# Gathers and scatters of whole 64-row blocks in an expert layer, instead of 16, 32, 48 or 64 rows

## The chip, the cores and the metric

The program runs on one core of one Trainium2 chip. The core has a matrix engine (TensorE, PE), a vector engine (VectorE, DVE), an activation engine (ScalarE, ACT), a general engine (GpSimd, POOL) and a queue engine (SyncE, SP), each with its own instruction stream, and sixteen DMA engines that move data between the device memory and the core's on-chip memory. PE, DVE, ACT, POOL and SP meet only through semaphores. The metric is the device time of one execution in microseconds, lower is better. Before the change the median of three runs was 1665.07 us (1664.3 to 1665.49).

## The reference, cut to what matters

The model has two decoder layers for 512 tokens of width 1024. Layer 0 is a state-space and recurrent mixer, layer 1 a latent attention; after each comes a mixture of 64 experts. Each token picks one group of eight experts and two experts in it, so there are 1024 assignments (token, expert) in each layer, sorted by expert. Cut to the expert part:

```python
e_flat = expert_id.reshape(-1)                 # 1024 assignments
order = jnp.argsort(e_flat)
tok_sorted = tok_flat[order]
x_disp = jnp.zeros((n_rows, dm), h.dtype).at[dest].set(hf[tok_sorted])      # gather rows by expert
def expert_block(args):
    xb, e = args
    return (jax.nn.silu(xb @ w1[e]) * (xb @ w3[e])) @ w2[e]
y_disp = lax.map(expert_block, ...)
out = jnp.zeros((n_tok, dm), h.dtype).at[tok_sorted].add(g_sorted[:, None] * y_disp[dest])
```

A row is 1024 float32, 4096 bytes. For the inputs that the reference sets up, its routing gives every expert between 1 and 61 assignments, 16 on average. Of the 128 blocks of both layers 73 have at most 16 rows, 46 have 17 to 32, 8 have 33 to 48, and one has 61.

## The kernel before, in words

An expert has a block of 64 row places, and two experts are one pair, so a layer's expert part is a loop over 32 pairs. For each pair six weight matrices of 1 MB each are loaded by SP (two up matrices and one down matrix for each of the two experts; `up_weights_load`, L1536, and `down_weights_load`, L1541) into one of three sets of buffers. PE transposes the 128 gathered rows (L1387), multiplies by the up weights (L1397), transposes the hidden values (L1406) and multiplies by the down weights (L1417). ACT and DVE empty PE's accumulators. Each engine's loop is written out in order, with semaphore waits; there is no scheduler. A buffer set is free for new weights when PE is done with the pair three places back, so SP's loads run up to three pairs ahead.

POOL moves the rows. For each pair it gathers the rows of the pair two places ahead from `hrow` in device memory (L1341) and scatters the results of the present pair to `ytok` (L1353), each by two indirect DMAs, one for each expert. The index of a place that holds no row lies beyond the bound (`bounds_check`), so that no row is moved for it. The first two pairs of a layer are gathered ahead of the loop, whole blocks of 64 (L1331). Within the loop the number of places that a DMA asks for is the expert's count rounded up to 16, 32, 48 or 64: DVE writes that quarter for each of the 64 experts into the tensor `used` (L1298 to L1302), and POOL reads the number into a register (L1362) and takes one of four branches (L1364), of which each holds a DMA of another size.

After the last pair the combine step of the layer loads `ytok` again (SP, L1691) and adds the rows to the tokens (DVE, L1700), once every scatter has landed. Each DMA raises its semaphore by 16; `s_xi` counts gathers, `s_yst` scatters, and `glink_at` is a helper that makes POOL wait for its own copy of the indices.

Of the kernel before, what the change touches and what calls it, by code (L numbers as in the profile page):

```python
# [7 lines left out]
I32 = mybir.dt.int32  # L8
ALU = mybir.AluOpType
# [19 lines left out]
NE = NG * EG  # L29
DE = 256  # L30
FC = DE // P
CAP = 64
QUART = CAP // 4
OVMAX = 2 * T // CAP - 1
NBLK = NE + OVMAX + 1
PAIR = 2 * CAP
# [8 lines left out]
NOROW = 8 * T  # L45
# [27 lines left out]
def hybrid_decoder(nc, a, out):  # L73
    ctx = ExitStack()
    with ctx:
        def sb(name, shape, dt=F32):
            return ctx.enter_context(nc.sbuf_tensor(name, shape, dt))

        def sem(name):
            return ctx.enter_context(nc.semaphore(name))  # L80
# [11 lines left out]
        blkidx = sb("blkidx", [P, 2, NBLK], I32)  # L92
        icol = sb("icol", [P, 8], I32)
        ovi = sb("ovi", [P, 17], I32)
        used = sb("used", [1, NE], I32)
        ps = ctx.enter_context(nc.psum_tensor("ps", [P, 8, 512], F32))

        ident = con[:, C_ID:C_ID + P]
# [48 lines left out]
        def vlink(ins):  # L147
            chain["v"] += 1
            ins.then_inc(s_v, 1)
            nc.vector.wait_ge(s_v, chain["v"])  # L150
# [16 lines left out]
        V, S, G, TE = nc.vector, nc.scalar, nc.gpsimd, nc.tensor  # L167
# [382 lines left out]
        def ts(o, p, s1, op1, s2=None, op2=None):  # L550
            if s2 is None:
                vlink(V.tensor_scalar(o, p, s1, None, op1))
            else:
                vlink(V.tensor_scalar(o, p, s1, s2, op1, op2))

        def stt(o, p, s, q, op1, op2):
            vlink(V.scalar_tensor_tensor(o, p, s, q, op1, op2))
# [250 lines left out]
        rows = [r1[:, 2560:6144], r3[:, 0:3584]]  # L808
# [318 lines left out]
        R2 = extra[:, 3072:4096]  # L1127
# [42 lines left out]
        s_dst = sem("s_dst")  # L1170
# [71 lines left out]
        def route_vector(l):  # L1242
# [24 lines left out]
            cnt = ps[:, 5, 0:NE]  # L1267
# [25 lines left out]
            tg, tab = R[0:CAP, 128:128 + NBLK], ps[0:CAP, 6, 0:NBLK]  # L1293
            V.wait_ge(s_hp, l + 1)
            ts(tg, tab, float(T - NOROW), ALU.is_ge, -float(T), ALU.mult)
            V.scalar_tensor_tensor(blkidx[0:CAP, 0, :], tab, float(NOROW), tg, ALU.add, ALU.add).then_inc(s_dst, 1)  # L1296
            V.tensor_scalar(blkidx[0:CAP, 1, :], tab, float(NOROW), None, ALU.add)
            quarters_ = R2[0:1, 0:NE]  # L1298
            ts(quarters_, cnt[0:1, :], float(QUART), ALU.is_gt)
            for j in range(2, CAP // QUART):  # L1300
                stt(quarters_, cnt[0:1, :], float(QUART * j), quarters_, ALU.is_gt, ALU.add)
            V.tensor_copy(used[:, :], quarters_).then_inc(s_dst, 1)  # L1302

            V.wait_ge(s_re, 2 * l + 2)
            vlink(V.reduce_sum(pg, t8e, AX.X))
# [29 lines left out]
        def ex_gather(l, p, j):  # L1335

            G.wait_ge(ml["s_xtp"][l], p - 1)
            G.sem_inc(s_gate2, 1)
            glink_at(G.tensor_copy(icol[0:CAP, 2 * j:2 * j + 2], blkidx[0:CAP, 0, bass.ds(2 * p, 2)]), s_ic[l][0], p - 1)
            def rows(g, n):  # L1340
                G.indirect_dma_start(xin[j][CAP * g:CAP * g + n, :], None, hrow[l],  # L1341
                                     bass.IndirectOffsetOnAxis(ap=icol[0:n, 2 * j + g:2 * j + g + 1], axis=0),
                                     bounds_check=T - 1, oob_is_err=False).then_inc(s_xi[l][j], 16)
            for g in range(2):
                quarters(2 * p + g, g, rows)

        def ex_scatter(l, p, j):

            G.wait_ge(ml["s_ye"][l], 2 * p + 2)
            G.sem_inc(s_gate2, 1)  # L1350
            glink_at(G.tensor_copy(icol[0:CAP, 4 + 2 * j:6 + 2 * j], blkidx[0:CAP, 1, bass.ds(2 * p, 2)]), s_ic[l][1], p + 1)  # L1351
            def rows(g, n):
                G.indirect_dma_start(ytok[l],  # L1353
                                     bass.IndirectOffsetOnAxis(ap=icol[0:n, 4 + 2 * j + g:5 + 2 * j + g], axis=0),
                                     yo[j][CAP * g:CAP * g + n, :], None, bounds_check=2 * T - 1, oob_is_err=False)\
                    .then_inc(s_yst[l][j], 16)
            for g in range(2):
                quarters(2 * p + g, g, rows)

        def quarters(e, g, rows):  # L1360

            n = G.value_load(used[0:1, bass.ds(e, 1)], min_val=0, max_val=CAP // QUART - 1)  # L1362
            for q in range(CAP // QUART):
                with G.If(n == q):  # L1364
                    rows(g, QUART * (q + 1))

        def glink_at(ins, s, n):
            ins.then_inc(s, 1)
            G.wait_ge(s, n)
            G.sem_inc(s_gate2, 1)  # L1370
# [104 lines left out]
        def moe_gpsimd(l):  # L1475
            G.wait_ge(s_hst, 64 * l + 16 * TC)
            G.wait_ge(s_dst, 2 * l + 1)
            first_gather(l, 0)
            first_gather(l, 1)
            G.wait_ge(s_dst, 2 * l + 2)  # L1480

            def two(i, last):
                for j in range(2):
                    p = 2 * i + j
                    if not last:
                        ex_gather(l, p + 2, j)
                    ex_scatter(l, p, j)
            with G.Fori(0, NPAIR // 2 - 1) as i:
                two(i, False)
            two(NPAIR // 2 - 1, True)  # L1490
# [343 lines left out]
        @block.vector  # L1834
        def _(v):
            v.memset(eps, EPS)
            vlink(v.memset(halfpi, math.pi / 2))
            v.nop().then_inc(s_eps, 1)
            for c in range(TC):
                norm_rows(0, c)  # L1840
            even_vector_rates()
            norm_vector(0, range(TC))
            v.wait_ge(s_con, 16)
            even_vector()
            for l in range(2):
                route_vector(l)
                moe_vector(l)
                for j in range(2):
                    v.wait_ge(s_yst[l][j], 8 * NE)
                extra_vector(l)  # L1850
                combine_vector(l)
                if l == 0:
                    for c in range(TC):
                        norm_rows(2, c)
                barrier(v, 1 + l)
                if l == 0:
                    norm_vector(2, range(TC))
                    v.wait_ge(s_pos2, 80)
                    odd_vector()
# [66 lines left out]
```

## Time and profile before

| what | us |
|---|---|
| median of three runs | 1665.07 |
| the profiled execution | 1663.6 |
| its span in the profile | 1661.2 |
| PE busy | 1337.5 (81%) |
| DVE, ACT busy | 474.4 (29%), 286.4 (17%) |
| POOL busy | 321.0 (19%) |

The profiled execution is 1.5 us under the median. The span starts with the first instruction and ends with the last; 2.4 us of the profiled execution lie around it. In the rows below "busy" leaves out register, branch and semaphore instructions, so that what POOL spends on reading a count and branching appears as idle time before its next DMA ("issue"). The busy share of DMA is the mean over sixteen engines and can pass 1 a little, as packets of one engine overlap. q0 is the queue of POOL's DMAs, q1 that of SP's. SPq is SP's queue: the duration of a row there is the time that SP needs to hand one DMA over, not the time of the transfer.

### The profile page before, as it was taken

How to read it: one execution, taken by the hardware profiler on the slowest of the kernel's cores; microseconds unless marked ns; L12 is line 12 of the kernel's file. 1: busy time of each engine (PE TensorE's matmuls, PEld its weight loads, DVE VectorE, ACT ScalarE, POOL GpSimd, SP SyncE). 2: the span in 40 equal slices, each digit the busy share in tenths (PEclk: the TensorE clock that was granted, in tenths of full speed). 3: DMA queues.
4: the chain of work that ended last, by engine and by line, in shares of the span. 5: the costliest groups of instructions: out<-in, count | busy, mean ns of one | idle time of the engine just before them, and what ended most of it. 6: DMA issues, size and time to landing. Idle time of an engine off the chain costs nothing.

```text
span 1661.2 us, 19392 instructions
## 1 busy us (share of the span) xinstructions
PE 1337.5 (81%) x6112; PEld 625.0 (38%) x6112; DVE 474.4 (29%) x904; ACT 286.4 (17%) x562; POOL 321.0 (19%) x435
## 2 busy tenths in 40 slices
PE   5988996987878778786589699967987888788882
PEld 4555453332333323332444376453432332333330
DVE  6996124111111111111407654152111111111112
ACT  3235110111000101010243443111111010101010
POOL 6313001332222221211000000002332222221210
PEclk8999996999999989998799799988999898989996
DMA  6104634999999999995220302266999999999984
GB/s 208 51 1 158 286 122 172 386 396 401 410 398 403 400 404 410 403 390 218 83 108 1 114 1 83 121 261 268 398 401 395 402 393 405 405 410 392 403 343 178
DMA packets 82420, 464.31 MB, mean 279 GB/s; under 512 B 13809, under 2 KB 16033, under 8 KB 32833
## 3 DMA queue, kind: packets, MB, share of 16 engines
q1 hardware_dynamic: 68640, 436.86, 66.6%
q0 software_dynamic: 12000, 20.48, 3.8%
q10 hardware_dynamic: 1728, 6.29, 0.9%
q8 instruction: 33, 0.54, 0.1%
q14 instruction: 19, 0.15, 0.0%
HBM read 454.59 MB, written 18.94 MB: 285 GB/s over the span
## 4 chain that ended last, share of the span: by engine, by line
PE 42%; SPq 31%; DVE 11%; DMA 7%; issue 6%; ACT 3%; POOLq 0%; POOL 0%; DVEq 0%; ACTq 0%
SPq L1536 20%; PE ps L1397 14%; SPq L1541 10%; PE ps L1417 6%; DMA ring<-in_moe_w 4%; PE ps L448 3%; PE ps L880 2%; PE ps L322 2%; PE ps L437 2%; PE ps L397 2%; DMA region_a<-ytok 1%; DVE ring L548 1%; PE ps L933 1%; PE ps L1387 1%; PE ps L951 1%
## 5 line engine op out<-in xcount | busy, mean ns | idle before, releaser
L1397 PE MATMUL ps<-ring,region_b 128*64 128x512 f32 x1408 | 349.5, 653 | 76.2 <-issue 50.9
L1397 PEld LDWEIGHTS ps<-ring,region_b 128*64 128x64 f32 x1408 | 117.1, 150 | 305.9 <-issue 269.4
L1502 DVE TENSOR_TENSOR extra<-extra,ps 128x256 f32<-128x256 f32 x64 | 26.9, 421 | 611.5 <-ACT extra L1453 570.3
L1397 PE MATMUL ps<-wbuf,region_b 128*64 128x512 f32 x320 | 162.3, 666 | 43.6 <-DMA region_a<-in_moe_w 27.8
L1417 PE MATMUL ps<-ring,extra 128*64 128x512 f32 x704 | 160.8, 598 | 34.8 <-DVE extra L1508 33.8
L1397 PE MATMUL ps<-region_a,region_b 128*64 128x512 f32 x320 | 162.5, 667 | 0.0
L1353 POOL DMA_INDIRECT ytok<-extra,icol x128 | 112.6, 879 | 162.4 <-issue 162.4
L1341 POOL DMA_INDIRECT region_b<-hrow,icol x120 | 111.2, 927 | 147.9 <-issue 147.9
L1453 ACT ACTIVATE extra<-ps 128x256 f32<-128x256 f32 x64 | 24.5, 383 | 588.7 <-PE ps L1397 571.0
L1515 DVE COPY extra<-ps 128x512 f32<-128x512 f32 x64 | 44.3, 692 | 248.1 <-PE ps L1417 248.1
L1397 PEld LDWEIGHTS ps<-wbuf,region_b 128*64 128x64 f32 x320 | 47.4, 153 | 153.1 <-issue 141.4
L1351 POOL COPY icol<-blkidx 64x2 int32 (+1 forms) x64 | 11.2, 176 | 461.6 <-DVE extra L1515 461.6
L1417 PEld LDWEIGHTS ps<-ring,extra 128*64 128x64 f32 x704 | 49.9, 136 | 115.3 <-issue 89.7
L1387 PEld LDWEIGHTS ps<-con,region_b 128*128 128x128 f32 x512 | 63.2, 195 | 65.4 <-issue 65.4
L1387 PE MATMUL ps<-con,region_b 128*128 128x128 f32 x512 | 75.7, 292 | 14.6 <-DMA region_b<-hrow,blkidx 14.6
L1417 PE MATMUL ps<-wbuf,extra 128*64 128x512 f32 x320 | 73.1, 597 | 16.8 <-DVE extra L1508 14.5
L1459 ACT ACTIVATE extra<-ps 128x512 f32<-128x512 f32 x64 | 38.2, 597 | 277.1 <-PE ps L1417 277.1
L322 PE MATMUL ps<-region_b,wbuf 128*128 128x512 f32 x128 | 55.8, 594 | 0.0
L1446 ACT ACTIVATE region_b<-ps 128x512 f32<-128x512 f32 x64 | 38.2, 597 | 82.2 <-PE ps L1387 74.2
L215 PE MATMUL ps<-con,region_a 128*128 128x128 f32 x128 | 19.4, 316 | 40.8 <-DVEq L164 28.3
L1497 DVE COPY region_b<-ps 128x512 f32<-128x512 f32 x64 | 44.3, 692 | 19.7 <-PE ps L1387 16.9
L1331 POOL DMA_INDIRECT region_b<-hrow,blkidx x8 | 9.7, 1214 | 196.2 <-DVE blkidx L1296 194.4
(286 smaller groups left out, 1541.0 us busy)
## 6 DMA issues: line engine op xcount, KB each, us to landing
ring<-in_moe_w SPq DMA_DIRECT2D x264, 1024.0 KB
wbuf<-in_moe_w SPq DMA_DIRECT2D x80, 1024.0 KB
region_a<-in_moe_w SPq DMA_DIRECT2D x40, 1024.0 KB
region_a<-ytok SPq DMA_DIRECT2D x16, 512.0 KB, 4.8
wbuf<-in_ev_w_in SPq DMA_DIRECT2D x3, 2048.0 KB, 18.4
wbuf<-in_ev_w_out SPq DMA_DIRECT2D x2, 2048.0 KB, 14.3
hrow<-region_a ACTq DMA_DIRECT2D x8, 512.0 KB, 10.7
wbuf<-in_mla_w_in SPq DMA_DIRECT2D x2, 1408.0 KB, 25.3
```

What stands on the lines that cost most here:

```text
L322: last = TE.matmul(ps[:, bank, :], w[:, k, m * P:(m + 1) * P], hT[:, k, :], start=k == 0, stop=k == KC - 1)
L448: last = TE.matmul(ps[:, 4 + (n + 2) % 4, :], lhs(k, n // 2), wout[n % 2][:, k, :], start=k == 0, stop=k == KC - 1)
L1341: G.indirect_dma_start(xin[j][CAP * g:CAP * g + n, :], None, hrow[l], bass.IndirectOffsetOnAxis(ap=icol[0:n, 2 * j + g:2 * j + g + 1], axi ...
L1353: G.indirect_dma_start(ytok[l], bass.IndirectOffsetOnAxis(ap=icol[0:n, 4 + 2 * j + g:5 + 2 * j + g], axis=0), yo[j][CAP * g:CAP * g + n, : ...
L1387: last = TE.transpose(ps[:, k // 4, (k % 4) * PAIR:(k % 4 + 1) * PAIR], xin_block(j, k), ident)
L1397: last = TE.matmul(ps[CAP * g:CAP * (g + 1), 2 + j, :], xtr[j][:, k, CAP * g:CAP * (g + 1)], up_weights(2 * slot + g, k), start=k == 0, st ...
L1417: last = TE.matmul(ps[CAP * g:CAP * (g + 1), 6 + nh, :], hidT[j][:, f, CAP * g:CAP * (g + 1)], w2[2 * slot + g][:, f * D + nh * 512:f * D ...
L1446: S.activation(xtr[j][:, 4:8, :].rearrange("p k s -> p (k s)"), ps[:, 1, :], ACT.Copy)\
L1497: V.tensor_copy(xtr[j][:, 0:4, :].rearrange("p k s -> p (k s)"), ps[:, 0, :])\
L1515: V.tensor_copy(yo[j][:, 0:512], ps[:, 6, :]).then_inc(ml["s_ye"][l], 1)
L1536: nc.sync.dma_start(w13[b][:, n, :], src).then_inc(s, 16)
L1541: nc.sync.dma_start(w2[b], src).then_inc(s, 16)
```

## The change

The gather and the scatter inside the loop always ask for all 64 places of a block. The function `quarters` with its register read and its branches goes, as do the tensor `used`, the constant `QUART`, and the DVE instructions that fill the tensor. The index lists, the bounds, the waits of the other engines and the order of the work stay as they are.

```diff
-            V.tensor_scalar(blkidx[0:CAP, 1, :], tab, float(NOROW), None, ALU.add)
-            quarters_ = R2[0:1, 0:NE]
-            ts(quarters_, cnt[0:1, :], float(QUART), ALU.is_gt)
-            for j in range(2, CAP // QUART):
-                stt(quarters_, cnt[0:1, :], float(QUART * j), quarters_, ALU.is_gt, ALU.add)
-            V.tensor_copy(used[:, :], quarters_).then_inc(s_dst, 1)
+            vlink(V.tensor_scalar(blkidx[0:CAP, 1, :], tab, float(NOROW), None, ALU.add))
+            V.nop().then_inc(s_dst, 1)
...
             for g in range(2):
-                quarters(2 * p + g, g, rows)
+                rows(g, CAP)
...
-        def quarters(e, g, rows):
-
-            n = G.value_load(used[0:1, bass.ds(e, 1)], min_val=0, max_val=CAP // QUART - 1)
-            for q in range(CAP // QUART):
-                with G.If(n == q):
-                    rows(g, QUART * (q + 1))
```

The lines of `ex_gather` and `ex_scatter` are changed alike. After the change all line numbers are lower: L1341 becomes L1335, L1353 becomes L1347, L1331 becomes L1325.

On POOL, at the head of the pair loop, the gather of one expert stood like this before (of four sizes, two are shown; one of the four DMAs is executed):

```order
L1339 COPY icol<-blkidx 64x2
L1362 REGISTER_ALU
L1362 TENSOR_LOAD used
L1362 ISA x2
L1364 COMPARE_AND_BRANCH
L1341 DMA region_b<-hrow,icol 16x1024
L1364 UNCONDITIONAL_BRANCH
L1364 COMPARE_AND_BRANCH
L1341 DMA region_b<-hrow,icol 32x1024
```

In the changed kernel the same place, with the scatter that follows it, is:

```order
L1333 COPY icol<-blkidx 64x2
L1335 DMA region_b<-hrow,icol 64x1024 x2
L1343 ISA
L1345 ISA
L1345 COPY icol<-blkidx 64x2
L1347 DMA ytok<-extra,icol 1024x1024 x2
```

Both DMAs of the pair now follow the copy of the indices directly, with 64 places each; nothing else is left between them on POOL.

On DVE, behind the table of places (`blkidx`) and before the gates, stood these rows before:

```order
L1297 TENSOR_SCALAR blkidx<-ps 64x80
L552 TENSOR_SCALAR extra<-ps 1x64
L557 SCALAR_TENSOR_TENSOR extra<-ps,extra 1x64 x2
L1302 CAST used<-extra 1x64
L1305 TENSOR_REDUCE smalls<-extra 128x4
```

and these stand there in the changed kernel:

```order
L1295 TENSOR_SCALAR blkidx<-ps 64x80
L1299 TENSOR_REDUCE smalls<-extra 128x4
```

Four small instructions on one partition are gone; the reduction that followed them moves up.

## Rows read from the trace of the kernel before

**Rows 1.** The page: DMA busy by slice, packets, and the queues (packets, MB, share).
```profile
DMA  6104634999999999995220302266999999999984
DMA packets 82420, 464.31 MB, mean 279 GB/s; under 512 B 13809, under 2 KB 16033, under 8 KB 32833
q1 hardware_dynamic: 68640, 436.86, 66.6%
q0 software_dynamic: 12000, 20.48, 3.8%
q10 hardware_dynamic: 1728, 6.29, 0.9%
```

**Rows 2.** Timeline of PE: start, duration; up products of pairs 7 and 31, layer 0.
```profile
367.51 7.09 PE L1397 MATMUL ps<-ring,region_b 128*64 128x512 f32 x32 [2.91 <-issue]
...
763.73 8.78 PE L1397 MATMUL ps<-ring,region_b 128*64 128x512 f32 x32 [2.31 <-issue]
```

**Rows 3.** The same in layer 1: pair 8 and pair 31.
```profile
1237.60 0.64 PE L1397 MATMUL ps<-wbuf,region_b 128*64 128x512 f32 x1 [2.88 <-DMA region_a<-in_moe_w]
...
1619.99 7.09 PE L1397 MATMUL ps<-ring,region_b 128*64 128x512 f32 x32 [0.72 <-issue]
```

**Rows 4.** Source view of L1536, SP's queue: duration ns minimum, median, maximum.
```profile
L1536 SPq DMA_DIRECT2D ring<-in_moe_w x176: 208/2082/7529, 162.7 to 1590.2; - x176
```

**Rows 5.** Timeline of SP, layer 0: start, duration.
```profile
378.70 12.20 SPq L1536 DMA_DIRECT2D ring<-in_moe_w  x4
391.08 4.92 SPq L1541 DMA_DIRECT2D ring<-in_moe_w  x2
396.27 4.08 SPq L1536 DMA_DIRECT2D wbuf<-in_moe_w  x2
400.64 6.83 SPq L1536 DMA_DIRECT2D region_a<-in_moe_w  x2
407.65 4.31 SPq L1541 DMA_DIRECT2D wbuf<-in_moe_w  x2
```

**Rows 6.** Windows: length, busy of PE, PEld, DVE, ACT, POOL, PEclk, DMA share, GB/s.
```profile
346.00:620.00 274.00, 218.82 (x964) 84.42 (x965) 36.29 (x68) 26.70 (x51) 68.01 (x103) 0.93 1.02 402
```

**Rows 7.** DMA view of 346 to 620 us, queues as in rows 1.
```profile
DMA packets 17310, 110.20 MB, mean 402 GB/s; under 512 B 3280, under 2 KB 3280, under 8 KB 4440
q1 hardware_dynamic: 14477, 105.43, 96.5%
q0 software_dynamic: 2832, 4.76, 5.0%
```

**Rows 8.** DMA view of 270.1 to 270.9 us: L1331, 64 places, 13 rows.
```profile
GB/s 1 0 2 2 2 1 615 205 0 0 205 0 0 0 205 0 0 0 205 0 0 0 410 205 205 0 410 0 0 0 1 1 0 0 1 0 0 0 0 0
DMA packets 78, 0.05 MB, mean 67 GB/s; under 512 B 65, under 2 KB 65, under 8 KB 78
```

**Rows 9.** DMA view of 275.8 to 276.5 us: L1341, 16 places, 10 rows.
```profile
GB/s 0 0 0 0 0 1 1 0 468 703 234 234 0 468 0 0 0 235 0 0 0 0 0 0 0 0 0 0 0 0 0 0 0 0 0 0 0 0 0 0
DMA packets 32, 0.04 MB, mean 59 GB/s; under 512 B 22, under 2 KB 22, under 8 KB 32
```

**Rows 10.** DMA view of 266.59 to 266.74 us: small packets of one L1331.
```profile
DMA packets 56, 0.00 MB, mean 1 GB/s; under 512 B 56, under 2 KB 56, under 8 KB 56
q0 software_dynamic: 56, 0.00, 16.4%
```

**Rows 11.** Timeline of POOL: L1331, then the last scatters of either layer.
```profile
268.57 0.94 POOL L1331 DMA_INDIRECT region_b<-hrow,blkidx  x1 [0.30 <-issue]
...
779.03 0.18 POOL L1351 COPY icol<-blkidx 64x2 int32<-64x2 int32 x1 [12.35 <-DVE extra L1515]
782.31 0.85 POOL L1353 DMA_INDIRECT ytok<-extra,icol  x1 [0.60 <-issue]
...
1633.59 0.18 POOL L1351 COPY icol<-blkidx 64x2 int32<-64x2 int32 x1 [8.67 <-DVE extra L1515]
1637.16 0.86 POOL L1353 DMA_INDIRECT ytok<-extra,icol  x1 [0.89 <-issue]
```

**Rows 12.** Chain that ended last, end of layer 0: start, duration, what.
```profile
782.31 2.43 DMA ytok<-extra,icol
```

**Rows 13.** The page's groups: xcount | busy, mean ns | idle before, releaser.
```profile
L1353 POOL DMA_INDIRECT ytok<-extra,icol x128 | 112.6, 879 | 162.4 <-issue 162.4
L1341 POOL DMA_INDIRECT region_b<-hrow,icol x120 | 111.2, 927 | 147.9 <-issue 147.9
L1387 PE MATMUL ps<-con,region_b 128*128 128x128 f32 x512 | 75.7, 292 | 14.6 <-DMA region_b<-hrow,blkidx 14.6
L1459 ACT ACTIVATE extra<-ps 128x512 f32<-128x512 f32 x64 | 38.2, 597 | 277.1 <-PE ps L1417 277.1
```

**Rows 14.** Timeline of DVE, layer 0: the removed instructions and the next wait.
```profile
264.14 0.20 DVE L552 TENSOR_SCALAR extra<-ps 1x64 f32<-1x64 f32 x1
264.38 0.46 DVE L557 SCALAR_TENSOR_TENSOR extra<-ps,extra 1x64 f32<-1x64 f32 x2
264.87 0.18 DVE L1302 CAST used<-extra 1x64 int32<-1x64 f32 x1
...
272.03 0.69 DVE L1497 COPY region_b<-ps 128x512 f32<-128x512 f32 x1 [2.45 <-PE ps L1387]
```

More of the change, by code:

```diff
@@ L32 @@
 CAP = 64
-QUART = CAP // 4
 OVMAX = 2 * T // CAP - 1
@@ L94, in hybrid_decoder @@
         ovi = sb("ovi", [P, 17], I32)
-        used = sb("used", [1, NE], I32)
         ps = ctx.enter_context(nc.psum_tensor("ps", [P, 8, 512], F32))
@@ L1357, in ex_scatter @@
             for g in range(2):
-                quarters(2 * p + g, g, rows)
-        def quarters(e, g, rows):
-            n = G.value_load(used[0:1, bass.ds(e, 1)], min_val=0, max_val=CAP // QUART - 1)
-            for q in range(CAP // QUART):
-                with G.If(n == q):
-                    rows(g, QUART * (q + 1))
+                rows(g, CAP)
         def glink_at(ins, s, n):
```

## The prediction

> **What bounds the kernel now.** I read the page first, then the pace of the pairs on PE, then SP's queue, then single row transfers in the DMA view. The page has DMA at nine tenths or more in nearly all slices of the two expert parts and not elsewhere [rows 1]. The reader should see there that these parts are a stream of weights, 6.29 MB a pair. PE's up products give the pace: from pair 7 to pair 31 of layer 0 there are 24 pairs in 763.73 - 367.51 = 396.2 us, 16.51 us each [rows 2]; in layer 1, from pair 8, 23 pairs in 382.4 us, 16.63 us each [rows 3]. PE itself is not full: in the stretch from 346 to 620 us it is busy 218.8 of 274 us, while the DMA engines are at 1.02 and move 402 GB/s [rows 6]. The third view says who pushes back. SP hands over one 1 MB load in a median of 2.08 us, though it can do it in 0.21 [rows 4], and its loads stand back to back with no wait between them [rows 5]: the DMA queues are full and SP is held at the handing over. So a pair costs what the DMA engines need for it, POOL's own instruction time (879 to 927 ns a DMA, and idle time in front of it) is covered, and this change has to be judged by what it puts on the sixteen DMA engines.
>
> An engine's time for a pair follows from the DMA view of the same stretch [rows 7]. 105.43 MB of weights in pieces of 8 KB are 12,870 pieces; 96.5% of 16 x 274 us over them is 0.329 us a piece, with its share of semaphore packets. A load of 128 partitions gives each engine 8 pieces, a pair 48: 15.8 us. The rest, up to 16.5 us, is POOL's queue: 5.0% of 16 x 274 us is 219 us for 3280 to 4440, that is 1160, rows of 4 KB and 1672 small packets.
>
> **What one engine carries.** This is the step on which the forecast rests. The rows are dealt to engines by their place in the block. A DMA of 16 places with 10 rows starts all ten in one wave (slices of 17.5 ns, 234 GB/s is one row) [rows 9]: one place for each engine. A DMA of 64 places with 13 rows starts 7 rows (1435 GB/s in steps of 205) and then, behind a gap, 6 more [rows 8]: seven engines, six of which have two. So with 64 places an engine has four, two neighbours among the first 32 and two among the last 32. The real rows of an expert always stand at the front of its block. With 16, 32 or 48 places the first engine has 1, 2 or 3 of them, all filled; with 64 it has 2 as soon as there are two rows, and more only above 32 rows. That the first places fall on the same engines in every DMA no view prints; the order in which single packets follow each other in the trace says so, for gathers and scatters, and I take it as given. What it would be otherwise stands with the first rival.
>
> Rows 8 are of a gather. The Trainium skill, "DMA: Bandwidth & Descriptors", section "The descriptor swizzle", gives each engine four neighbouring partitions, and four more 32 further on, in a transfer of 128. That is the same shape as the two and two of rows 8; a rule that gave four neighbours to an engine at 64 places would put four rows on the first one and is the last rival.
>
> From the routing counts the first engine has 194 rows in layer 0 and 192 in layer 1 now, gathers and scatters together (about 6.0 a pair), and 270 and 270 then (8.4 a pair). The engines of the back half lose what it gains; the bytes moved stay the same. But a load is complete only when all sixteen have delivered, so the fullest engine sets the pace.
>
> **The sum.** In the stretch that the stream bounds lie the gathers from pair 3 on (58 blocks a layer) and the scatters of pairs 0 to 29 (60 blocks). On the first engine, 91 + 90 rows of layer 0 become 123 + 127, and 88 + 88 of layer 1 become 123 + 125: 69 and 72 more, together 141.
>
> The price of a row is bounded by the same view [rows 7]. If small packets cost nothing, a row is 219 / 1160 = 0.189 us. If a row costs half of an 8 KB piece, 0.164 us, the small ones cost (219 - 190) / 1672 = 17 ns. A place without a row is a small packet too: the 13-row DMA of 64 places has 65 of them [rows 8]. Alone they cost 16.4% of 16 x 0.15 us over 56, 7 ns [rows 10]. The counts rounded up ask for 6528 places now, for 4096 rows, and 2432 stay empty; 256 DMAs of 64 leave 12,288 empty, 9856 more. On the first engine, whose places are all filled now, 118 blocks x 4 places a layer leave 472 - 250 and 472 - 248 empty in the stretch, together 446. Either pairing gives the same: 141 x 0.164 + 446 x 0.017 = 30.7 us, or 141 x 0.189 + 446 x 0.007 = 29.8 us. The engines' share of 1.02 says that packets overlap by 2%, so I take 29.6 us. The bounds are both low prices, 141 x 0.164 + 446 x 0.007 = 26 us, and both high ones, 34 us; a small packet might still be dearer in a full queue than in rows 10, which I keep in the upper end.
>
> **What is saved.** POOL's count reads and branches stand as idle time, 162.4 us before 128 scatters and 147.9 before 120 gathers [rows 13]. Nearly all is covered: PE waited only for the gathers ahead of the loop (14.6 us, L1331, unchanged), and ACT's use of the output buffer never waited for a scatter [rows 13]. It shows only where a layer ends. There the chain goes from POOL's copy through the second scatter into the combine step [rows 12]: copy to second scatter is 3.10 us in layer 0 and 3.39 in layer 1 [rows 11]. Without it, by the spacing of L1331, 0.30 + 0.94 + 0.30 = 1.54 us. That saves 1.56 + 1.85 = 3.4 us, less a second row on an engine at each end (2 x 0.16): 3.1 us. Bounds: nothing, if the gap behind the copy belongs to the copy; 4.6 us, if both gaps vanish. The DVE instructions removed are 0.84 us a layer; DVE then waits 2.45 us for PE's transposes [rows 14], so they are worth nothing.
>
> Sum: 29.6 - 3.1 = +26.5 us, 1663.6 to 1690.1 us for an execution like the profiled one; the median of the runs lies 1.5 us above that one: **1691.5 us**, pace 17.0 to 17.1 us a pair. Its own range is 1677 to 1706.
>
> **Rivals.** *The bytes bind, not the fullest engine.* Then the layout is worth nothing and the 9856 small packets are shared by sixteen: 9856 x 0.007 to 0.017 / 16 = 4.3 to 10.5 us, less 3.1: 1666 to 1672.5. The same comes out nearly if the first places of successive DMAs fall on different engines. For it: DMA is at 1.02, all are busy. Against it: SP is held up by full queues while the average engine has 15.8 + 0.8 us of packets, 16.3 after the overlap, and PE gets a pair only every 16.5 to 16.6. The Trainium skill, same page, section "Where 436 GB/s comes from", has loads from device memory bound at about 358 GB/s a core; by that rule only bytes count and this rival's time comes out. The trace does not agree with the figure: it has 402 [rows 6].
>
> *A later engine is the slowest (faster).* If an engine of the middle, say the eighth, is slow for reasons of its own, it sets the pace now, and it loses rows: 5.1 and 5.5 a pair become 4.1 and 4.0. That is 1.25 x 0.164 us less, against some 11 more small packets of 7 to 17 ns: about -0.09 us a pair, -5.6 us over 60 pairs, and -3.1 at the ends: 1656. It decides once that engine is slower than the first by more than (8.4 - 4.0) x 0.164 = 0.7 us a pair, 4%. No view here separates engines. The Trainium skill, same page, section "Latency and other measured facts", names engines 7 and 15 as usually slower; no run here shows it. Against it: 16.5 us is what the first engine's packets add up to, 15.8 + 6.0 x 0.164 = 16.8, less 2%, without any slowness.
>
> *Scatters are dealt otherwise.* Rows 8 show a gather. If a scatter of 64 gave four neighbours to an engine, the first would carry about 221 more rows than counted, 36 us less some small packets: 1724. For it: no view shows a scatter of few rows with 64 places. Against it: gathers and scatters are dealt by the same places of the on-chip tile.
>
> **How the numbers follow.** Forecast 0.70; bytes 0.13; a later engine 0.08; costlier scatters, or small packets at several times my price, 0.09. The range leaves out most of the last two: 1667 to 1708. Within 0.2% (1661.7 to 1668.4, about what a measurement tells from no change) falls about half of the bytes case and an edge of the others: 0.10. Faster 0.07, slower 0.83.
>
> **What would show it.** The up products come every 17.0 to 17.1 us in the stream of both layers; a pace unchanged at 16.5 refutes the main step. SP's median hand-over rises with it, to about 2.15 us. The DMA share falls under 1.0 and the rate to some 390 GB/s, since the emptier engines run dry: were the bytes the bound, share and rate would stay. Packets under 512 B rise by 9856 to 23,665, q0's to 21,856, at the same 20.48 MB. POOL's idle time before L1335 and L1347 falls to below a third, and from the last copy to the second scatter it takes about 1.5 us.

## The result and the profile after

The changed kernel takes 1686.81 us (median of 4 runs, 1685.97 to 1688.21) against 1664.68 us (1662.22 to 1665.49) for the kernel before in the same session: a ratio of 1.0136 [1.0119, 1.0154], 22.1 us slower. The forecast was slower, at 1691.5 us. The profiled execution is one of 1685.97 us with a span of 1684.1 us; that of before was 1663.6 us, so the two traces stand 22.4 us apart.

The page of the kernel after, with the lines that answer to [rows 1]:

```profile
DMA  5104644999999999994120302276999999999974
DMA packets 92273, 464.33 MB, mean 276 GB/s; under 512 B 23665, under 2 KB 25889, under 8 KB 42689
q1 hardware_dynamic: 68640, 436.86, 66.2%
q0 software_dynamic: 21856, 20.52, 4.2%
q10 hardware_dynamic: 1728, 6.29, 0.9%
```

The bytes are the same to 0.02 MB; only q0, POOL's queue, has 9856 packets more, all of them under 512 B, which are the empty places. So neither more weights nor more rows explain 22 us. The timeline of PE in the kernel after shows where the time lies: start, duration, the up products of pairs 7 and 31 of layer 0, then of pairs 8 and 31 of layer 1, as in [rows 2, 3]. L1384 was L1397 before; below L1523 was L1536, L1335 and L1347 were L1341 and L1353.

```profile
366.83 8.78 PE L1384 MATMUL ps<-ring,region_b 128*64 128x512 f32 x32 [4.56 <-issue]
...
773.39 8.63 PE L1384 MATMUL ps<-ring,region_b 128*64 128x512 f32 x32 [2.48 <-issue]
...
1251.30 1.11 PE L1384 MATMUL ps<-wbuf,region_b 128*64 128x512 f32 x1 [3.92 <-DMA region_a<-in_moe_w]
...
1643.70 7.09 PE L1384 MATMUL ps<-ring,region_b 128*64 128x512 f32 x32
```

Layer 0: (773.39 - 366.83) / 24 = 16.94 us a pair, where it was 16.51. Layer 1: (1643.70 - 1251.30) / 23 = 17.06, where it was 16.63. Each layer loses 0.43 us a pair on average, in all its parts, though not evenly: from pair 7 to 15, 15 to 23 and 23 to 31 of layer 0 it is 0.64, 0.37 and 0.28 us a pair, by the starts in the two traces. It is the stream that got slower, not one place in it. The windows of the kernel after (same columns as [rows 6]) and its source view of the line that hands over the 1 MB loads (as [rows 4]):

```profile
346.00:620.00 274.00, 221.87 (x942) 82.99 (x940) 34.17 (x64) 25.25 (x48) 66.42 (x96) 0.91 1.02 397
```

```profile
L1523 SPq DMA_DIRECT2D ring<-in_moe_w x176: 328/2070/8236, 162.2 to 1613.3; - x176
```

PE now does 942 matmuls in the stretch where it did 964, and the rate is 397 GB/s for 402. But the DMA share is still 1.02, and SP's median hand-over is 2.07 us for 2.08: neither of these two rows says that the stream is slower. The share is a mean over sixteen engines, and in the middle of the stream none of them seems to run dry. It is otherwise where a layer's weights end. These are windows of the last 30 us before the last weight packets of layer 1 (1624.4, 1648.1 and 1605.1 us), for the kernels before and after and for e2_rotate, an experiment below in which all sixteen engines have nearly the same number of rows:

```profile
1594.00:1624.00 30.00, 25.36 (x116) 9.84 (x114) 4.27 (x8) 3.15 (x6) 3.90 (x6) 0.94 0.76 298
1618.00:1648.00 30.00, 24.09 (x106) 9.48 (x106) 4.27 (x8) 3.16 (x6) 3.99 (x6) 0.89 0.56 212
1575.00:1605.00 30.00, 24.38 (x119) 9.97 (x117) 4.27 (x8) 3.16 (x6) 3.99 (x6) 1.00 0.99 396
```

In the changed kernel the mean engine is at work for 0.56 of this time, while the last loads are still on their way; with even engines it is 0.99. SP's loads run up to three pairs ahead, so the likely reading is that the emptier engines work on later loads in the middle and are done early at the end. No view shows single engines.

What the change was to remove is gone as well. POOL's groups on the page of the kernel after answer to the first two of [rows 13]: count, busy, mean ns, idle before.

```profile
L1347 POOL DMA_INDIRECT ytok<-extra,icol x128 | 118.0, 922 | 76.1 <-POOL icol L1345 55.5
L1335 POOL DMA_INDIRECT region_b<-hrow,icol x120 | 115.6, 963 | 71.3 <-POOL icol L1333 52.0
```

The idle time before the two fell by 86 and 77 us and the end came later all the same: that engine was never on the path in the stream. At the layers' ends it was, and the timeline of POOL in the kernel after shows the gain, as in [rows 11]: the copy of the indices, then both scatters of the last pair.

```profile
788.54 0.18 POOL L1345 COPY icol<-blkidx 64x2 int32<-64x2 int32 x1 [13.58 <-DVE extra L1502]
789.58 0.89 POOL L1347 DMA_INDIRECT ytok<-extra,icol  x1 [0.85 <-POOL icol L1345]
790.78 0.90 POOL L1347 DMA_INDIRECT ytok<-extra,icol  x1 [0.30 <-issue]
...
1657.30 0.18 POOL L1345 COPY icol<-blkidx 64x2 int32<-64x2 int32 x1 [9.37 <-DVE extra L1502]
1658.33 0.89 POOL L1347 DMA_INDIRECT ytok<-extra,icol  x1 [0.85 <-POOL icol L1345]
1659.53 0.90 POOL L1347 DMA_INDIRECT ytok<-extra,icol  x1 [0.31 <-issue]
```

From the copy's end to the second scatter it is 2.06 and 2.05 us, where it was 3.10 and 3.39: 2.4 us saved in all. A gap of 0.85 us stays behind the copy.

### The profile page after: what moved, and what is told of

It is laid out like the page before. It is cut to its first block and busy times, and to the rows that moved or that the text cites. A ratio compares the mean times of both kernels' runs of the same rounds, so it can differ in the third digit from the quotient of the medians.

```text
span 1684.1 us, 17409 instructions
## 1 busy us (share of the span) xinstructions
PE 1351.3 (80%) x6112; PEld 629.3 (37%) x6112; DVE 474.0 (28%) x896; ACT 286.6 (17%) x562; POOL 330.6 (20%) x434
## 3 DMA queue, kind: packets, MB, share of 16 engines
HBM read 474.06 MB, written 39.85 MB: 305 GB/s over the span
## 5 line engine op out<-in xcount | busy, mean ns | idle before, releaser
L1384 PE MATMUL ps<-ring,region_b 128*64 128x512 f32 x1408 | 362.8, 674 | 89.0 <-issue 56.4
L1384 PEld LDWEIGHTS ps<-ring,region_b 128*64 128x64 f32 x1408 | 119.7, 155 | 329.6 <-issue 284.9
L1384 PE MATMUL ps<-wbuf,region_b 128*64 128x512 f32 x320 | 162.2, 666 | 43.6 <-DMA region_a<-in_moe_w 22.4
L1384 PE MATMUL ps<-region_a,region_b 128*64 128x512 f32 x320 | 162.3, 666 | 0.0
L1347 POOL DMA_INDIRECT ytok<-extra,icol x128 | 118.0, 922 | 76.1 <-POOL icol L1345 55.5
L1335 POOL DMA_INDIRECT region_b<-hrow,icol x120 | 115.6, 963 | 71.3 <-POOL icol L1333 52.0
L1384 PEld LDWEIGHTS ps<-wbuf,region_b 128*64 128x64 f32 x320 | 47.5, 153 | 153.3 <-issue 144.2
L1384 PEld LDWEIGHTS ps<-region_a,region_b 128*64 128x64 f32 x320 | 47.5, 154 | 0.0
```

Source lines behind the costliest of these rows:

```text
L1347: G.indirect_dma_start(ytok[l], bass.IndirectOffsetOnAxis(ap=icol[0:n, 4 + 2 * j + g:5 + 2 * j + g], axis=0), yo[j][CAP * g:CAP * g + n, : ...
L1384: last = TE.matmul(ps[CAP * g:CAP * (g + 1), 2 + j, :], xtr[j][:, k, CAP * g:CAP * (g + 1)], up_weights(2 * slot + g, k), start=k == 0, st ...
```

## Experiments

The theories, with the letters that some of the expectations use (D and E are explained where they occur). **A**: the fullest of the sixteen engines sets the pace, and dealing rows by 64 places puts more of them on the first engine. **B**: the 9856 added small packets cost the time, by their number. Formed on the way: **C**: what counts is not the engine but which partitions of the on-chip tile the rows crowd. **F**: scattered rows are the dear ones, gathered rows cheap.

To tell A from B one must move rows between engines and leave the number of packets alone. All kernels that do so keep the changed kernel's 64 places and only choose at which place of its block a row stands. A table of 64 constants gives, for each place, the row that stands there; e is the engine by the dealing that the prediction took, n the number of the place on it:

```diff
+    s = np.arange(CAP)
+    e, n = s % 32 // 2, 2 * (s // 32) + s % 2
+    c[:, C_P:C_P + CAP] = e + 16 * n
...
-            tt(hot_s, tcount[:, None, 0:CAP].to_broadcast([P, 8, CAP]),
+            tt(hot_s, con[:, C_P:C_P + CAP][:, None, :].to_broadcast([P, 8, CAP]),
```

Rows on an engine in the stream, counted from the routing of layer 0 by that dealing (first to last engine; layer 1 is like it):

```
before       181 179 177 177 175 167 162 152 148 118  84  63  53  42  26  18
after        250 240 224 196 171 149 141 124 106  79  54  46  44  40  32  26
e + 16*n     181 175 166 153 145 133 126 116 110 105  95  94  90  83  77  73
the same, each block starting 5 engines on: 115 to 126 on every engine
4*e + n      462 404 312 257 177  92  76  56  28  16   8   8   8   8   8   2
```

**e1_spread** is the edit above on the changed kernel: consecutive rows on consecutive engines.

> The changed kernel (64 places), with the rows of a block put on its places in another order: rows 0 to 15 go one to each DMA engine, rows 16 to 31 a second one to each, and so on. Same DMAs, same rows, same empty places. Theory A (the fullest DMA engine sets the pace): the first engine holds again what it held before the change (181 and 176 rows in the stream of the two layers, against 250 and 248 in the changed kernel), so the time falls back to before, plus some 590 small packets on that engine at 7 to 17 ns (4 to 10 us), less 2.4 us at the layers' ends: 1666 to 1673 us. Theory B (the 9856 added small packets cost, spread over all engines): nothing that B counts has changed, 1686 to 1688 us.

Measured: 1651.68 us, ratio to the kernel before 0.9936 [0.9911, 0.9962]; pace 16.39 and 16.46 us a pair. The same instructions, bytes and packets as the changed kernel, and 35 us less.

**e2_rotate** adds the rotation: a block's first row starts five engines further on than that of the block before.

```diff
+            ts(ov8, blkf, 5.0 / 16, ALU.mult, -15.0 / 32, ALU.add)
+            ts(ov8, ov8, ROUND, ALU.add)
+            ts(ov8, ov8, -ROUND, ALU.add)
+            stt(destf, blkf, 5.0, destf, ALU.mult, ALU.add)
+            stt(destf, ov8, -16.0, destf, ALU.mult, ALU.add)
+            ts(ov8, destf, float(CAP), ALU.is_ge, -float(CAP), ALU.mult)
+            tt(destf, destf, ov8, ALU.add)
```

> As e1_spread, and each block starts on another engine (five further than the block before), so that all sixteen engines hold nearly the same: at most 126 and 122 rows in the stream instead of 181 and 176 before the change. Seven small DVE instructions a layer are added for it (about 1.5 us each layer on the way to the first gather). Theory A: 109 rows less than before on the fullest engine at 0.16 to 0.19 us, 17 to 21 us, against some 700 small packets (5 to 12 us), 3 us of DVE and -2.4 us at the ends: 1650 to 1660 us, faster than both kernels. Theory B: the empty places are those of the changed kernel, 1687 to 1690 us.

Measured: 1641.80 us, 0.9869 [0.9848, 0.9889]; pace 16.18 and 16.24.

**e3_crowd** goes the other way: four consecutive rows on one engine.

```diff
-    c[:, C_P:C_P + CAP] = e + 16 * n
+    c[:, C_P:C_P + CAP] = 4 * e + n
```

> The changed kernel with four neighbouring rows of a block on each engine (rows 0 to 3 on the first, 4 to 7 on the second): same DMAs, rows and empty places, but the first engine holds 462 and 468 rows in the stream instead of 250 and 248 (before the change 181 and 176). Theory A: 573 rows more than before at 0.15 to 0.19 us, hardly an empty place left on that engine, -2.4 us at the ends: 1748 to 1771 us. Theory B: as the changed kernel, 1686 to 1688 us.

Measured: 1770.22 us, 1.0643 [1.0619, 1.0667]; pace 18.35 and 18.43. Layer 1 of these three, timelines of PE at the up products of pairs 8 and 31: e1_spread,

```profile
1228.23 0.64 PE L1388 MATMUL ps<-wbuf,region_b 128*64 128x512 f32 x1 [1.57 <-DMA region_a<-in_moe_w]
...
1606.91 8.78 PE L1388 MATMUL ps<-ring,region_b 128*64 128x512 f32 x32 [2.37 <-issue]
```

e2_rotate,

```profile
1227.22 0.64 PE L1395 MATMUL ps<-wbuf,region_b 128*64 128x512 f32 x1 [1.10 <-DMA region_a<-in_moe_w]
...
1600.67 7.09 PE L1395 MATMUL ps<-ring,region_b 128*64 128x512 f32 x32 [2.27 <-issue]
```

and e3_crowd.

```profile
1304.52 1.11 PE L1388 MATMUL ps<-wbuf,region_b 128*64 128x512 f32 x1 [3.62 <-DMA region_a<-in_moe_w]
...
1728.30 7.09 PE L1388 MATMUL ps<-ring,region_b 128*64 128x512 f32 x32 [1.37 <-issue]
```

The differences of the starts over 23 pairs are the paces of layer 1. Three kernels with the same 64 places, bytes and packets lie 128 us apart, in the order of their fullest engine; they differ in the place of a row, and e2_rotate has seven small DVE instructions a layer more. That is theory A, and theory B can't give it. The price of a row on the fullest engine follows from the layouts, with 30 pairs to a layer: from e2_rotate to the changed kernel 249 - 124 = 125 rows and 0.79 us a pair, 0.19 us a row; from the changed kernel to e3_crowd 216 rows and 1.39 us, 0.19 as well. It is a mean price: e1_spread lies between the first two, and the step from e2_rotate to it costs 0.12 us a row, the step from it to the changed kernel 0.24. e3_crowd also shows in mid-stream the sign that the changed kernel shows only at the layer's end: with only a few engines left to bind, the mean share falls under 1.0 (its window in layer 1, columns as in [rows 6]).

```profile
1250.00:1480.00 230.00, 175.87 (x730) 65.19 (x727) 25.72 (x49) 19.33 (x37) 53.87 (x78) 0.88 0.98 369
```

**e4_min32** asks the same of the kernel before, with its branches: every block takes at least 32 places, so that rows fall two to an engine, with few added empty places.

```diff
-            ts(quarters_, cnt[0:1, :], float(QUART), ALU.is_gt)
+            ts(quarters_, cnt[0:1, :], -1.0, ALU.is_gt)
```

> The kernel before with one constant changed, so that a block asks for at least 32 places (32, 48 or 64). The counts, branches and register reads stay. The first engine then has two neighbouring rows of every block, 246 and 243 in the stream, nearly as in the changed kernel, but almost no empty place. Theory A: 132 rows more than before at 0.15 to 0.19 us, 1685 to 1690 us, so that nearly the whole loss of the change is there with few of its small packets. Theory B: some 2000 more empty places instead of 9856, a fifth of the loss, 1668 to 1671 us.

Measured: 1683.72 us, 1.0114 [1.0090, 1.0138]; pace 16.87 and 16.93, with 246 and 243 rows on the fullest engine. Nearly the whole loss is there, although reads and branches are still in. What lies between it and the changed kernel is 3.1 us, and the latter saves 2.4 us at the ends: about 5.5 us for 9 more rows (1.7 us at 0.19) and 444 more empty places on the first engine, some 9 ns an empty place. That is a rough estimate across small differences: the kernel before alone has medians of 1664.68 and 1662.81 us beside these two.

**e6_gather64** rounds up the gathers of the kernel before to 64 places and leaves the scatters in quarters.

```diff
-                quarters(2 * p + g, g, rows)
+                rows(g, CAP)
```

> Half of the change: the gathers ask for all 64 places, the scatters keep 16, 32, 48 or 64 with their branches. Theory A (the fullest DMA engine sets the pace): 67 of the 141 added rows and about half of the added empty places come to the first engine, and nothing is saved at the layers' ends, so 11 to 14 us more than before, 1676 to 1679 us. Theory B (the added empty places cost by their number, 40 ns each on an engine): 4752 of 9856, also about half, 1676 us; this run tells whether gather and scatter both contribute, not the two theories apart.

Measured: 1672.60 us, 1.0045 [1.0028, 1.0062]; pace (768.28 - 367.19) / 24 = 16.71 and (1628.14 - 1241.28) / 23 = 16.82. Slower, but by 8 us, less than expected; from this came theory F. The pace does not bear it out: it rises by 0.20 and 0.19 us a pair, where the whole change costs 0.43. That is a little under half, as 67 of the 141 added rows are.

**e7_no_rows** is the changed kernel with the stream's gathers and scatters of layer 1 all empty (they get the indices of an empty block).

```diff
-blkidx[0:CAP, 0, bass.ds(2 * p, 2)]
+(blkidx[0:CAP, 0, NBLK - 2:NBLK] if l else blkidx[0:CAP, 0, bass.ds(2 * p, 2)])
```

and the same with `blkidx[0:CAP, 1, ...]` for the scatters.

> The changed kernel in which every gather and scatter of layer 1's loop asks for 64 empty places (its index columns are replaced by an empty one), and the combine step of layer 1 reads layer 0's result rows: the rows of layer 1 are left out, their DMAs are not. Layer 0 is as in the changed kernel. Theory A: without the 8.4 rows a pair on the first engine the pace in layer 1 falls from 17.06 us a pair to 48 weight pieces and 16 empty places, 15.6 to 15.8 us, and the run to 1655 to 1660 us. Theory B: all empty places are still there, and more of them, so the pace in layer 1 stays at 17 us or rises.

Measured: 1626.73 us, 0.9773 [0.9757, 0.9790]. Pairs 8 to 31 of layer 1 take 14.81 us on average, but that is not the pace of the stream: up to pair 10 PE still finds its loads ready and needs some 12.9 us a pair, as in the first pairs of this layer in the kernels before and after too. From there on the pairs come evenly, and from pair 15 to pair 31 the pace is (1582.20 - 1341.06) / 16 = 15.07 us.

```profile
1341.06 7.09 PE L1384 MATMUL ps<-ring,region_b 128*64 128x512 f32 x32 [1.85 <-DMA ring<-in_moe_w]
...
1582.20 7.09 PE L1384 MATMUL ps<-ring,region_b 128*64 128x512 f32 x32 [0.35 <-issue]
```

Its DMA view from 1250 to 1480 us (queues as in [rows 7]):

```profile
DMA packets 18179, 96.01 MB, mean 417 GB/s; under 512 B 6462, under 2 KB 6462, under 8 KB 6462
q1 hardware_dynamic: 13184, 95.99, 100.5%
q0 software_dynamic: 4995, 0.02, 1.3%
```

4995 small packets of POOL's queue take 1.3% of 16 x 230 us, 9.6 ns each, and the weights 100.5%, over 11,718 pieces of 8 KB: 0.316 us. 48 of these and sixteen small packets, less the 2% of overlap, are 15.0 us; the pace is 15.07. So sixteen empty places a pair and engine cost about 0.15 us, even in a full queue. That was the upper bound the prediction had kept open.

**e8_halves** and **e9_apart** test theory C, since e1_spread moved rows over partitions and engines at once. e8_halves keeps e1_spread's rows on each engine and takes other partitions for them; e9_apart does that with the changed kernel's.

```diff
-    c[:, C_P:C_P + CAP] = e + 16 * n
+    c[:, C_P:C_P + CAP] = e + 16 * (n ^ (2 * (e % 2)))
```

```diff
-    c[:, C_P:C_P + CAP] = e + 16 * n
+    c[:, C_P:C_P + CAP] = 2 * e + s // 32 + 32 * (s % 2)
```

> As e1_spread (row 0 to 15 one to each engine, the same rows on each engine), but on odd engines the first row lies in the second half of the block, so that 16 rows stand on 64 partitions and not on every second of 32. Theory C (what makes e1_spread faster than before is that the rows' partitions crowd less, so that weight pieces wait less): a further gain of some us, mean weight piece under 324 ns, 1645 to 1650 us. Theory D (only the number of rows on each engine counts): as e1_spread, 1650 to 1654 us.

> The changed kernel with the same rows on each engine as it has (rows 0 and 1 on the first, 2 and 3 on the second), but the two of them 32 places apart and each engine's pair on even places, so that 16 rows stand on 16 spread partitions and not on the first 16. Theory C (crowded partitions make weight pieces wait): the time falls below the changed kernel, by about the 5 ns a weight piece that e1_spread had less, 2832 pieces, 10 to 14 us: 1672 to 1678 us. Theory D (only the rows on each engine count): 1685 to 1688 us.

Measured: e8_halves 1652.15 us, 0.9929 [0.9912, 0.9947], as e1_spread; e9_apart 1686.89 us, 1.0133 [1.0113, 1.0152], as the changed kernel. C has fallen; the engine counts, and it also shows that the dealing taken in the prediction holds for both halves of the 64 places.

**e10_no_gather** and **e11_no_scatter** take e7_no_rows apart: of layer 1's stream only the gathers, or only the scatters, are empty.

> The changed kernel in which the gathers of layer 1's loop ask for 64 empty places; the scatters keep their rows. Left out: the input rows of layer 1's experts behind the first two pairs. Without any rows the pace of layer 1 had fallen from 17.06 to 14.8 us a pair. Theory E (gathered and scattered rows cost the same): half of the 2.25 us, a pace of 15.9 us, 1656 to 1658 us. Theory F (scattered rows cost twice as much, as the half change suggests with 8 us of 24): about a third of it, 16.3 us a pair, 1663 to 1667 us.

> The other half: the gathers of layer 1 keep their rows, the scatters of its loop ask for 64 empty places, and the combine step of layer 1 reads layer 0's result rows. Left out: the scattered results of layer 1. Theory E: as e10_no_gather, 15.9 us a pair, 1656 to 1658 us. Theory F: two thirds of the 2.25 us go, 15.6 us a pair, 1645 to 1650 us.

Measured: e10_no_gather 1642.66 us, 0.9866 [0.9850, 0.9883], layer 1 at 15.47 us a pair from pair 8 to 31; e11_no_scatter 1667.58 us, 1.0014 [1.0002, 1.0026], layer 1 at 16.50. From pair 15 on, where all are bound by the stream, it is (1601.77 - 1352.27) / 16 = 15.59 and (1626.71 - 1363.93) / 16 = 16.42, and the changed kernel has (1643.70 - 1372.68) / 16 = 16.94: gathers are worth 1.35 us a pair and scatters 0.52. Together that is 1.87, the difference to e7_no_rows. F has the wrong sign. The DMA views of the same stretch say why: the changed kernel,

```profile
DMA packets 16229, 91.33 MB, mean 397 GB/s; under 512 B 4617, under 2 KB 4617, under 8 KB 5548
q1 hardware_dynamic: 12019, 87.50, 96.0%
q0 software_dynamic: 4210, 3.83, 5.5%
```

e10_no_gather, where q0 holds 504 scattered rows,

```profile
DMA packets 17760, 96.48 MB, mean 419 GB/s; under 512 B 5734, under 2 KB 5734, under 8 KB 6238
q1 hardware_dynamic: 12960, 94.39, 98.4%
q0 software_dynamic: 4800, 2.08, 3.3%
```

and e11_no_scatter, where it holds 468 gathered ones.

```profile
DMA packets 16786, 91.56 MB, mean 398 GB/s; under 512 B 5378, under 2 KB 5378, under 8 KB 5846
q1 hardware_dynamic: 12306, 89.63, 98.1%
q0 software_dynamic: 4480, 1.93, 3.7%
```

With small packets at 9.6 ns a scattered row takes (3.3% x 3680 - 4296 x 0.0096) / 504 = 0.159 us and a gathered one (3.7% x 3680 - 4012 x 0.0096) / 468 = 0.209 us. And the gathers lengthen the weights' own packets. q1's share over its pieces is 0.331 us a piece in the changed kernel and 0.330 with gathers alone, but 0.314 with scatters alone and 0.316 with neither. Per pair that is 48 x 0.016 = 0.8 us, beside 4.2 gathers x 0.209 = 0.9 us: 1.7 less 2%, against 1.35 measured. For scatters 4.2 x 0.159 = 0.7 against 0.52. Both estimates are about a quarter too high; they rest on shares that are rounded and are means over sixteen engines. Why a gather does so and a scatter doesn't, these runs don't show.

**e12_ahead** is e2_rotate with four of its seven DVE instructions worked out of the block's base while DVE still waits for the counts.

```diff
+            ts(wrap8, base8, 5.0 / (16 * CAP), ALU.mult, -15.0 / 32, ALU.add)
+            ts(wrap8, wrap8, ROUND, ALU.add)
+            ts(wrap8, wrap8, -ROUND, ALU.add, -16.0, ALU.mult)
+            stt(rot8, base8, 5.0 / CAP, wrap8, ALU.mult, ALU.add)
```

> e2_rotate with four of its seven added DVE instructions placed ahead of the wait for the counts, where DVE is idle; the same rows on the same engines. Three of about 0.2 us remain on the way to the first gather, four fewer than in e2_rotate in each layer: 1 to 2 us less than e2_rotate, 1639 to 1642 us, and the same pace of 16.2 us a pair.

Measured: 1641.46 us, 0.9849 [0.9825, 0.9874], not to be told from e2_rotate. Either of the two beats both kernels: some 22 us less than before, and 45 less than after, with whole blocks and no branches.

## Why the prediction was right

*The fullest engine sets the pace.* Right, and shown: e2_rotate, e1_spread, the changed kernel and e3_crowd have one number of packets and bytes and four paces, in the order of their fullest engines; e4_min32 has nearly the whole loss without the empty places.

*The dealing of rows to engines.* Taken from two short stretches [rows 8, 9], with one statement that no view printed. The runs bear it out for gathers and scatters: a layout worked out from it evens the engines (e2_rotate) or crowds them (e3_crowd), and rows exchanged within one engine change nothing (e8_halves, e9_apart). The rival of four neighbours on an engine at 64 places is out too; what such a crowding costs is seen in e3_crowd, 83 us over the changed kernel, because its rows were put so on purpose.

*The engine term, 29.6 us.* This is the term that was mis-sized. Measured are 0.43 us a pair in both layers, over 60 pairs 26 us, where 0.49 was forecast; from the first up product to the last the two layers are 12.4 and 13.7 us longer. The prices were not too high: e2_rotate to e3_crowd give 0.19 us a row on average, the upper bound. What does not hold exactly is that the count of the first engine alone gives the pace. The prediction put the pace of before down to its first engine, with 181 rows. e1_spread has a first engine that is as full, and runs 0.12 to 0.17 us a pair faster than before. By the counts above, eight engines of before lie within 30 rows of the fullest, four of e1_spread and three of after. One reading is that with many engines nearly equal one or another is late for almost every load, and that the change gave back this part. It is argued, not shown: no run changed the number of full engines alone. And e2_rotate speaks against it. There all sixteen are nearly equal, yet its 16.21 us a pair (the mean of both layers) is just what 0.19 us a row gives from the changed kernel's 17.00 and e3_crowd's 18.39; by the same line e1_spread is 0.12 us a pair too fast. The weights' pieces are shorter in e1_spread too, as the DMA views from 1250 to 1480 us show for before,

```profile
q1 hardware_dynamic: 12206, 88.89, 96.8%
q0 software_dynamic: 2204, 3.76, 4.7%
```

and for e1_spread.

```profile
q1 hardware_dynamic: 12267, 89.33, 96.4%
q0 software_dynamic: 4435, 3.78, 5.4%
```

96.8% of 3680 us over 10,851 pieces is 0.328 us, 96.4% over 10,905 is 0.325; 48 x 0.003 is 0.14 us a pair, the size of the difference. Which is cause and which effect stays open.

*The small packets.* 9.6 ns, inside the bounds of 7 to 17.

*The layers' ends, -3.1 us.* 2.4 us came: the first gap of 0.85 us behind the copy belongs to the copy, a bound the prediction named, and 0.30 us from L1331 was the wrong row for it. The remainder, 22.4 - 26.0 + 2.4 = -1.2 us, fits no term: layer 0's experts begin some 2.8 us earlier in this one profile, after work that the change doesn't touch. So of the 26.5 us forecast 22.4 came: 3.6 less in the engine term and 1.2 less in this remainder, against 0.7 less saved at the ends.

*Signs.* Right: pace, packets, rate in its direction (397 GB/s; 390 was said). Wrong: in mid-stream the DMA share didn't fall under 1.0, SP's hand-over didn't rise (2.07 us for 2.15), and POOL's idle time fell to a half, not below a third. Of share and rate the prediction had said that they would stay were the bytes the bound; by the share in mid-stream alone one would have taken the wrong rival. There only e3_crowd's 0.98 shows it, with nearly twice as many rows on one engine. The emptier engines do run dry, as the prediction said, but at the layer's end: 0.56 in the last 30 us against 0.76 before. *Bytes bind* is refuted by the layouts. The Trainium skill, "DMA: Bandwidth & Descriptors", section "Where 436 GB/s comes from", gives about 358 GB/s a core as the bound for such loads; e7_no_rows has 417 in the stream. *A later engine is slowest* is refuted as well: taking rows off the later engines made the kernel slower, not faster, and e2_rotate, which gives the last engine at least 115 rows where before has 18, is faster than before.

## What to carry to other kernels

Where, as here, a stream of large loads fills the DMA queues, an indirect DMA beside it is priced by the engine that gets most of its rows, not by its bytes or its packets: count the rows per engine before changing the shape of a block, and spread them, since the place of a row in its block is free. Empty places cost little (some 10 ns each on their engine), and taking branches off an engine that is not on the path gained nothing; to pad a block is cheap once its rows are dealt evenly. A mean over sixteen queues that reads "full" doesn't say that they are evenly loaded: look at the end of the stream, where the emptier ones are done early, and vary the balance at equal bytes.

## What the runs showed of the hardware

The page's line for device memory counts an empty place as if its row had moved. The page of before,

```profile
HBM read 454.59 MB, written 18.94 MB: 285 GB/s over the span
```

and of after:

```profile
HBM read 474.06 MB, written 39.85 MB: 305 GB/s over the span
```

19.5 MB more read and 20.9 MB more written are 4753 and 5105 rows of 4096 bytes, together 9858; 9856 empty places were added. e6_gather64, which pads the gathers alone, has 474.06 MB read and 18.94 written. The queues' own bytes are unchanged and the time doesn't show them, so this line can't be read as traffic where an indirect DMA leaves places out.

A gathered row costs more than its own packet: with the gathers the mean 8 KB weight packet was 5% longer (0.314 to 0.330 us), while about as many scattered rows did not change it (0.316 without any, 0.314 with them). And in mid-stream the sixteen engines' mean share stayed at 1.02 whether the first engine had 124 or 250 rows; in the last 30 us of layer 1 it was 0.99 and 0.56.
